# A shared six-slab ring, and a router with the distance table moved behind it, in a two-block transformer kernel

**Profiler page.** One profiled execution on the slowest core, in us unless ns is written; L12 is line 12 of the kernel. 1 busy time (PEld: TensorE's weight loads), 2 busy tenths in 40 slices (PEclk: granted clock), 3 DMA queues, 4 the chain that ended last, 5 costly groups with the idle time before them and its releaser, 6 DMA issues.

```text
span 3080.9 us, 34324 instructions
## 1 busy us (share of the span) xinstructions
PE 2892.0 (94%) x13334; PEld 2373.8 (77%) x13334; DVE 2063.1 (67%) x2910; ACT 1697.4 (55%) x2271; POOL 32.9 (1%) x55
## 2 busy tenths in 40 slices
PE   7998899999887999999999989989899999898998
PEld 6887688788765888888888868877778788776786
DVE  5576655556663898889888965478655454587553
ACT  5545254555532777777777754355454444555543
POOL 0000000000001000000000000000000000000000
PEclk9998899999987999999999989999999999999999
DMA  6443455454432999999999965544455555444453
GB/s 220 152 129 118 135 170 187 151 177 137 135 114 98 342 349 338 344 350 345 340 340 352 346 233 184 189 138 160 141 172 185 171 190 185 142 159 150 163 184 111
DMA packets 173657, 633.63 MB, mean 206 GB/s; under 512 B 19520, under 2 KB 19520, under 8 KB 173488
## 3 DMA queue, kind: packets, MB, share of 16 engines
q1 hardware_dynamic: 170752, 621.88, 59.1%
q0 software_dynamic: 2736, 9.49, 0.9%
HBM read 629.20 MB, written 2.10 MB: 205 GB/s over the span
## 4 chain that ended last, share of the span: by engine, by line
PE 85%; DVE 10%; ACT 3%; issue 1%; DMA 1%; SPq 0%; DVEq 0%; ACTq 0%; POOLq 0%
PE ps L1304 26%; PE ps L1306 25%; PE ps L1305 25%; DVE wlo L737 2%; PE ps L1416 2%; DVE CA L1180 2%; PE ps L1493 1%; PE ps L1540 1%; PE ps L1336 1%; PE ps L1403 0%; PE ps L1402 0%; DVE XN L905 0%; DVE Z L1267 0%; PE ps L1604 0%; DMA raw<-in_W 0%
## 5 line engine op out<-in xcount | busy, mean ns | idle before, releaser
L737 DVE TENSOR_TENSOR wlo<-raw,whi 128x1024 fp32r<-128x1024 f32 x1182 | 1395.4, 1222 | 553.0 <-ACT whi L301 542.4
L301 ACT ACTIVATE whi<-raw 128x1024 fp32r<-128x1024 f32 x1182 | 1199.4, 1058 | 600.5 <-PE ps L1306 542.7
L1304 PE MATMUL ps<-whi,XH 128*128 128x512 f32 (+1 forms) x2192 | 873.8, 399 | 42.6 <-DVE XL L755 17.7
L1305 PE MATMUL ps<-wlo,XH 128*128 128x512 f32 (+1 forms) x2192 | 859.1, 392 | 0.0
L1306 PE MATMUL ps<-whi,XL 128*128 128x512 f32 (+1 forms) x2192 | 859.1, 392 | 0.0
L1304 PEld LDWEIGHTS ps<-whi,XH 128*128 128x128 f32 x2192 | 418.9, 191 | 136.4 <-DVE XL L755 22.0
L1306 PEld LDWEIGHTS ps<-whi,XL 128*128 128x128 f32 x2192 | 418.0, 191 | 87.4
L1305 PEld LDWEIGHTS ps<-wlo,XH 128*128 128x128 f32 x2192 | 419.4, 191 | 82.7 <-issue 0.5
L1304 PE MATMUL ps<-whi,XEH 128*128 128x512 f32 x704 | 283.6, 403 | 1.4 <-DVE XEL L986 1.4
L1306 PE MATMUL ps<-whi,XEL 128*128 128x512 f32 x704 | 278.5, 396 | 0.0
L1305 PE MATMUL ps<-wlo,XEH 128*128 128x512 f32 x704 | 278.1, 395 | 0.0
(11 more groups left out here) (358 smaller groups left out, 2464.6 us busy)
## 6 DMA issues: line engine op xcount, KB each, us to landing
raw<-in_W SPq DMA_DIRECT2D x1182, 512.0 KB, 5.3
GP<-in_ffn_post_g POOLq DMA_DIRECT2D x4, 512.0 KB, 3.8
X<-in_x SPq DMA_DIRECT2D x1, 1024.0 KB, 5.0
skew<-RB POOLq DMA_DIRECT2D x4, 256.0 KB, 2.8
RB<-skew POOLq DMA_DIRECT2D x8, 128.0 KB, 2.4
GP<-in_mix_post_g POOLq DMA_DIRECT2D x2, 512.0 KB, 3.9
out<-X SPq DMA_DIRECT2D x1, 1024.0 KB, 4.0
mload<-in_cum_sums POOLq DMA_DIRECT2D x1, 768.0 KB, 8.7
```

What stands on the lines that cost most here:

```text
L301: act.activation(k.whi[:, slot, part], k.raw[:, slot, part], ACT.Copy).then_inc(*k.up("act_hi"))
L737: dve.tensor_tensor(k.wlo[:, slot, part], k.raw[:, slot, part], k.whi[:, slot, part], ALU.subtract).then_inc(*k.up("dve_lo"))
L1304: pe.matmul(ps, xh, k.whi[:, slot, cols], start=first, stop=False)
L1305: pe.matmul(ps, xh, k.wlo[:, slot, cols], start=False, stop=False)
```

**Timings so far.**

- time before, median of 3 runs: 3084.37 us (3081.85 to 3086.14)
- profiled execution: its own time, and its span: 3082.72 us, 3080.9 us
- busy TensorE matmul / weight load: 2892.0 us (94%) / 2373.8 us (77%)
- busy VectorE / ScalarE / GpSimd: 2063.1 us (67%) / 1697.4 us (55%) / 32.9 us (1%)
- read from HBM: 629.20 MB, 205 GB/s over the span
- the chain that ended last: PE 85%, DVE 10%, ACT 3%, issue 1%, DMA 1%

**Computes.**

```python
def moe_swiglu(h, router_w, w1, w3, w2):
    t = h.reshape(bsz * seq, d)
    logits = jnp.einsum('td,de->te', t, router_w).astype(jnp.float32)
    top_vals, top_idx = lax.top_k(logits, TOP_K)          # TOP_K = 2
    top_w = jax.nn.softmax(top_vals, axis=-1)
    gates = jnp.sum(jax.nn.one_hot(top_idx, N_EXPERTS) * top_w[..., None], axis=1)
    out = jnp.zeros_like(t)
    for e in range(N_EXPERTS):                            # 8, D_FF = 2816
        a = t @ w1[e]
        b = t @ w3[e]
        out = out + gates[:, e:e + 1] * ((jax.nn.silu(a) * b) @ w2[e])
    return out
...
        bias = rel_bias[t5_bucket(t_pos[None, :, None] - idx)]   # sparse_attention
```

**Modification.** The rests are written over the raw slabs: raw and wlo become one ring of six slabs, and a slot is loaded again when TensorE is done with the slab that was in it. whi keeps its ring of three. The tiles are laid out in another order in SBUF, and the router's tables get space of their own, so that they are loaded and split earlier. The distance matmuls and their copy move into the first expert, behind its first group. The routing on VectorE has fewer steps, in another order: selection first, the gained XN beside the prefix counts, the slots of the first expert, and only then gates, second positions and flag.

```diff
-        self.raw = self.sb("raw", [P, RING, SLAB])
+        r = self.overlays("region_w", RAW * SLAB, [("raw", [P, RAW, SLAB], F32)], [("wlo", [P, RAW, SLAB], F32R)])
+        self.raw, self.wlo = r["raw"], r["wlo"]
         self.whi = self.sb("whi", [P, RING, SLAB], F32R)
-        self.wlo = self.sb("wlo", [P, RING, SLAB], F32R)
...
+    def place_of(self):
+        return (self.n + self.shift) % RAW
...
# Sync.slabs
-            slot = self.slot()
+            slot = self.place_of()
+            if self.n >= RAW:
+                sp.wait_ge(k.of("pe_slab"), self.n - RAW + 1)
             for h in range(2):
                 part = slice(h * HALF, (h + 1) * HALF)
-                if self.n >= RING:
-                    sp.wait_ge(k.of("dve_lo"), 2 * (self.n - RING) + h + 1)
...
# Scalar.hi
-                act.wait_ge(k.of(f"land{slot}{h}"), 16 * (self.n // RING + 1))
-                act.activation(k.whi[:, slot, part], k.raw[:, slot, part], ACT.Copy).then_inc(*k.up("act_hi"))
+                act.wait_ge(k.of(f"land{at}{h}"), 16 * (self.n // RAW + 1))
+                act.activation(k.whi[:, slot, part], k.raw[:, at, part], ACT.Copy).then_inc(*k.up("act_hi"))
...
# Vector.lo
-                dve.tensor_tensor(k.wlo[:, slot, part], k.raw[:, slot, part], k.whi[:, slot, part], ALU.subtract).then_inc(*k.up("dve_lo"))
+                dve.tensor_tensor(k.wlo[:, at, part], k.raw[:, at, part], k.whi[:, slot, part], ALU.subtract).then_inc(*k.up("dve_lo"))
...
# Vector.first_max
-        self.step(dve.tensor_tensor(A, src, bc(m), ALU.is_equal))
-        self.step(dve.tensor_tensor(A, A, RI, ALU.mult))
+        for t in range(NT):
+            x = dve.scalar_tensor_tensor(out=A[:, t, :], in0=src[:, t, :], scalar=m[:, t:t + 1], in1=RI, op0=ALU.is_equal, op1=ALU.mult)
+        self.step(x)
...
# Vector.moe (router_tables and bias_rows, once here, run after the first and the second mixer)
+        dve.wait_ge(*k.at("e.n.rs"))
         dve.wait_ge(*k.at("e.lg"))
...
-        self.first_max(LG, M1, OH1, RI)
+        self.first_max(LG, M1, OH1)
         self.step(dve.scalar_tensor_tensor(out=B, in0=OH1, scalar=-BIG, in1=LG, op0=ALU.mult, op1=ALU.add))
-        self.first_max(B, M2, OH2, RI)
+        self.first_max(B, M2, OH2)
+        self.step(tt(SEL, OH1, OH2, ALU.add), "e.sel")
         self.step(tt(W2, M2, M1, ALU.subtract), "e.w2")
+        dve.wait_ge(*k.at("e.gb"))
+        for t in range(NT):
+            x = dve.scalar_tensor_tensor(out=k.XN[:, t, :], in0=k.X[:, t, :], scalar=rs[:, t:t + 1], in1=k.GB[:], op0=ALU.mult, op1=ALU.mult)
+        x.then_inc(*k.up("dve_step", "e.xn"))
+        dve.wait_ge(*k.at("e.cum"))
+        self.step(ts(A, ps[:, 5, 0:16].rearrange("p (t e) -> p t e", t=NT), 1.0, None, ALU.add))
+        self.step(tt(A, A, SEL, ALU.mult))
+        self.step(ts(POS, A, -1.0, None, ALU.add))
+        self.slots("x", 0, POS)
         dve.wait_ge(*k.at("e.w2e"))
...
# Tensor
+    def distances(self, g):
+        pe, k = self.eng, self.k
+        if g:
+            return
...
+        pe.wait_ge(*k.at("rbb"))
+        pe.wait_ge(*k.at("hot"))
+        pe.wait_ge(*k.at("e.flag"))
+        for h in range(4):
+            mm = pe.matmul(k.ps[:, 4 + h, :], rbb[:, h, :], k.bias_tmp[0:REL_BUCKETS, 4:4 + 2 * S], start=True, stop=True)
+        mm.then_inc(*k.up("pe_prod", "dist"))
...
# Tensor.experts
-            self.up(U, 1, None, (lambda t: self.scatter(T, e - 1, t)) if e else None)
+            self.up(U, 1, None, (lambda t: self.scatter(T, e - 1, t)) if e else self.distances if U == "x.e0" else None)
+            if U == "x.e0":
+                pe.wait_ge(*k.at("distc"))
...
# Tensor.moe
-        for h in range(4):
-            mm = pe.matmul(ps[:, 4 + h, :], rbb[:, h, :], k.bias_tmp[0:REL_BUCKETS, 4:4 + 2 * S], start=True, stop=True)
-        mm.then_inc(*k.up("pe_prod", "dist"))
         pe.wait_ge(*k.at("e.n3.l"))
         pe.wait_ge(*k.at("e.rws"))
-        pe.wait_ge(*k.at("distc"))
...
-        pe.wait_ge(*k.at("e.flag"))
         self.experts("x", GATE)
+        pe.wait_ge(*k.at("e.flag"))
```

More of the change, by code:

```diff
@@ L40 @@
 RING = 3
+RAW = 6
 LEAD = 2
@@ L114, in memory @@
     def memory(self):
-        self.raw = self.sb("raw", [P, RING, SLAB])
+        r = self.overlays("region_w", RAW * SLAB, [("raw", [P, RAW, SLAB], F32)], [("wlo", [P, RAW, SLAB], F32R)])
+        self.raw, self.wlo = r["raw"], r["wlo"]
         self.whi = self.sb("whi", [P, RING, SLAB], F32R)
-        self.wlo = self.sb("wlo", [P, RING, SLAB], F32R)
+        self.XH = self.sb("XH", [P, KT, S], F32R)
+        self.XL = self.sb("XL", [P, KT, S], F32R)
+        n = 9 * SEG
+        z = self.overlays("region_z", n, [("Z", [P, n], F32)], [
+            ("GH", [P, FT, S], F32R), ("GL", [P, FT, S], F32R),
+            ("SG", [P, 3, NT, S], F32), ("GN", [P, 3, NT, S], F32),
+        ], [
+            ("GH_", [P, FT, P], F32R), ("GL_", [P, FT, P], F32R),
+            ("SG_", [P, 3, S], F32), ("GN_", [P, 3, S], F32),
+            ("XEH", [P, KT, P], F32R), ("XEL", [P, KT, P], F32R),
+            ("PM", [P, NT, P], F32),
+            ("PT", [P, S], F32R),
+            ("YH", [P, D], F32R), ("YL", [P, D], F32R),
+            ("GB", [P, D], F32), ("mo", [P, 512], F32),
+        ], [
+            ("Z2", [P, 12 * NT * CW], F32),
+            ("HP", [P, 2, 30 + S], F32), ("CA", [P, 2, S], F32), ("CB", [P, 2, S], F32),
+            ("QT", [P, 2, S], F32), ("KTT", [P, 2, S], F32), ("QI", [P, 2, S], F32),
+            ("LG", [P, 4, S], F32), ("SCO", [P, 2, S], F32), ("WRK", [P, 2, S], F32), ("m8", [P, 16], F32),
+        ])
+        self.Z, self.GH, self.GL, self.SG, self.GN, self.GH_, self.GL_ = (z[n] for n in ("Z", "GH", "GL", "SG", "GN", "GH_", "GL_"))
+        self.SG_, self.GN_, self.XEH, self.XEL, self.PM, self.PT, self.YH = (z[n] for n in ("SG_", "GN_", "XEH", "XEL", "PM", "PT", "YH"))
+        self.YL, self.GB, self.mo, self.Z2, self.HP, self.CA, self.CB, self.QT = (z[n] for n in ("YL", "GB", "mo", "Z2", "HP", "CA", "CB", "QT"))
+        self.KTT, self.QI, self.LG, self.SCO, self.WRK, self.m8 = (z[n] for n in ("KTT", "QI", "LG", "SCO", "WRK", "m8"))
         self.X = self.sb("X", [P, NT, D])
         self.XN = self.sb("XN", [P, NT, D])
[L120 to L124, removed]
         b = self.overlays("region_b", 6816, [
@@ L150, in memory @@
         self.gvb, self.ones, self.ones1, self.mask_load, self.GP, self.bias_tmp = (b[n] for n in ("gvb", "ones", "ones1", "mask_load", "GP", "bias_tmp"))
[L152 to L174, removed]
@@ L175, in memory @@
-        self.KTT, self.QI, self.LG, self.SCO, self.WRK, self.m8 = (z[n] for n in ("KTT", "QI", "LG", "SCO", "WRK", "m8"))
+        self.ident = self.sb("ident", [P, P])
+        self.small = self.sb("small", [P, 192])
+        self.pcols = self.sb("pcols", [P, PCOLS])
+        self.RW, self.RWH, self.RWL = self.sb("RW", [P, KT, NE]), self.sb("RWH", [P, KT, NE], F32R), self.sb("RWL", [P, KT, NE], F32R)
+        self.iota_, self.iota, self.ltri = self.sb("iota_", [P, P]), self.sb("iota", [P, P]), self.sb("ltri", [P, 3, P])
@@ L223, in again @@
         kept = self.n
-        self.n, self.shift, self.limit = 0, MOE_BASE % RING, NE * FF_SLABS + LEAD
+        self.n, self.shift, self.limit = 0, MOE_BASE, NE * FF_SLABS + LEAD
         with self.k.aside("again_"):
@@ L294, in hi @@
                 return
-            slot = self.slot()
+            slot, at = self.slot(), self.place_of()
             if self.n >= RING:
@@ L480, in turn, with up @@
         act.activation(GH[:, 2 * g:2 * g + 2, :], src, ACT.Copy).then_inc(*k.up("act_split", f"{T}.gh{g}"))
-    def up(self, T, tiles, norm=None):
+    def up(self, T, tiles, norm=None, after_first=None):
         for g in range(FF_GROUPS):
             self.hi(2)
-            if 0 < g < FF_GROUPS - 1:
-                self.turn(T, g - 1, tiles)
-            elif g:
+            if g:
                 self.turn(T, g - 1, tiles)
             self.gate(T, g, tiles, norm)
+            if g < NT and after_first:
+                after_first(g)
     def down(self, T, tiles, between=None):
@@ L527, in place @@
             self.gathered(T, e + 1, j - 2)
+    def distances(self, g):
+        act, k = self.eng, self.k
+        if g:
+            return
+        act.wait_ge(*k.at("dist"))
+        act.activation(k.RB[:].rearrange("p t h l -> p (t h l)").rearrange("p (h l) -> p h l", h=4), k.ps[:, 4:8, :], ACT.Copy).then_inc(*k.up("act_step", "distc"))
     def experts(self, T):
@@ L535, in experts @@
             U = f"{T}.e{e}"
-            self.up(U, 1)
+            self.up(U, 1, None, self.distances if U == "x.e0" else None)
             self.down(U, 1, lambda j: self.place(T, e, j))
@@ L543, in moe @@
         self.norm_in("e.n", lambda i: k.pcols[:, LCOLS + 8 + i:LCOLS + 9 + i])
-        act.wait_ge(*k.at("dist"))
-        act.activation(k.RB[:].rearrange("p t h l -> p (t h l)").rearrange("p (h l) -> p h l", h=4), k.ps[:, 4:8, :], ACT.Copy).then_inc(*k.up("act_step", "distc"))
```

(84 more changed lines are left out.)

**Forecast.** The kernel was taken as bound by a serial chain around the router and by TensorE everywhere else. 3084.4 - 18.5 (router) + 3.6 (distance matmuls) + 0.5 (table) - 1 (ring) = 3069 us, range 3058 to 3077.

**After the run.** The kernel now needs 1.3% less time.

The changed kernel takes 3042.51 us (3041.52 to 3044.48) against 3084.12 us before: ratio 0.9866, 95% interval 0.9849 to 0.9883, 41.6 us faster.

The account below looks back on a forecast made before the run.

Parts of the forecast that it names:

- the deeper ring of slabs: Expert stretch: slot loads issued earlier by about one conversion; credited 1 us, as TensorE waits only 8.4 us for converted slabs.
- the first: Expert stretch, TensorE-bound: time taken out of the chain ahead comes off the end; time added to TensorE inside goes on.
- The low end of the range: Router: 3058 us, the case in which the earlier router matmuls keep the full clock.
- The router's chain: Serial chain ahead of the experts: earlier router matmuls, shorter selection and fewer steps before the slots save together 18.5 us.
- the removed pieces: Router: about 15.3 us before its matmuls, 2.6 in selection, about 0.9 after prefix counts, less some 0.3 for XN; 18.5.
- The end of the router's matmuls: Router: matmuls start near 948.8 instead of 964.1 us, about 15.3 us sooner, their 13.79 us length left alone.
- the 24 small VectorE instructions: Router, up to the selection: a stretch 5.30 us long shrinks to about half, saving 2.6 us.
- the steps behind the selection: Router, after the prefix counts: fewer steps before the slots save about 0.9 us; the XN multiplication costs some 0.3.
- The distance matmuls: Moved into the first expert, at full clock they add half of 7.19 us, 3.6 us.
- the table and the ring together: Expert stretch: distance matmuls add 3.6 us, the table's 2 MB round trip 0.5, the ring takes off 1.
- The stated way to the other side: Expert stretch: in-place subtraction a fifth slower makes VectorE the bound, about 3110 us; chance of a slower kernel 0.04.

**Why the prediction fell short.**

The forecast was 3069 us, 15 us faster; the change made it 41.6 us faster. The direction and the router were right, one cause was not seen, and one term, the deeper ring of slabs, was sized too small.

**The main cause was missed: the new layout in SBUF, the on-chip memory, lets two fifths of the matmuls that stream the slabs follow each other 5.5 ns sooner, worth 22.3 of the 41.6 us.** Of these 11,064 matmuls, 4488 take their weights from the work region (the experts' tokens XEH and XEL, the gated values GH and GL). In the kernel before, this region stood 32 bytes off the streamed slabs, modulo 256 bytes; in the changed one the offset is zero, and the distance from one matmul's start to the next falls from 233.2 to 227.7 ns. Moving the region in the changed kernel by 32 bytes, with nothing else changed, gave 3064.79 us, 22.3 us more; padding it in the kernel before so that the offset was zero, with old rings and old router, gave 3065.54 us against 3084.53; moving everything together by 32 bytes changed nothing (3042.45 us).

**The step that failed** was the first: that the expert stretch, in which TensorE is busy 801.32 of 801.50 us, could be changed only by what is taken out ahead of it or put into it. A busy share says that an engine is never without work, not that each piece is as short as it can be. The page before had the sign: matmuls of one shape, 128 x 128 weights and 512 columns of f32, took 392 ns with weights from XH and 395 with weights from XEH or GH, although XH's mean held the half-clock matmuls too. And the diff's other layout was read as bookkeeping. The low end of the range was kept for an earlier router at full clock; that did not come, the granted clock there stayed at 0.51.

**The router's chain was sized right.** The sum of the removed pieces was 18.5 us; the stretch from the mixer's last addition to the first expert matmul went from 51.92 to 33.51 us, 18.4 less. The end of the router's matmuls, which kept their 13.8 us, came 15.5 us earlier where 15.3 were forecast; the 24 small VectorE instructions in 5.30 us became a selection of 3.10 us, 2.2 us less against 2.6; the steps behind the selection got 0.7 us shorter, against a net 0.6 that the forecast took from no measurement.

**The distance matmuls cost what was forecast.** Half of 7.19 us, 3.6, was expected at full clock; they took 3.69.

**Without the faster matmuls the forecast holds.** With the region moved back by 32 bytes, which leaves the ring, the router and the table as changed, the kernel took 3064.79 us, inside the range of 3058 to 3077 us and 4 us from 3069. In its trace the router's stretch is again 18.4 us shorter than before, and the expert stretch 4.1 us longer (825.8 us), where the table and the ring together were to add 3.1.

**The ring was sized too small, and why is shown only in part.** Six slots in place of three were credited with 1 us, as TensorE waited only 8.4 us for converted slabs in the kernel before; the changed kernel with the old three slots took 3054.84 us, 12.3 more. The profiled execution of it, the fastest of four at 3050.40 us, lost 7.5 us in the expert stretch: 4.6 in the gate and up part of the first expert, into which the change had moved the distance table's transfers, and most of the rest after the last gate and up part. In the experts between, three slots kept pace with the faster matmuls. In the kernel before, with the offset made zero, its old rings and its table ahead of the experts, they did not: the expert stretch got only 4.4 and 8.8 us shorter in two traces, while with six slots the same offset shortened it by 17.3 us. So both the faster matmuls and the table's transfers give the deeper ring something to save. How the 12.3 us divide between them, and what the ring is worth beside the slower matmuls, was not measured.

**The stated way to the other side did not come.** It was that VectorE, writing the rests over the raw slabs, would subtract a fifth slower. The subtraction in place took 1221 ns against 1222.

A sentence of the Trainium skill bears on the cause: "TensorE: Matmul & The Clock Gate", section "Step-by-step: what each phase is for", says "Loading the next tile's weights doesn't steal SBUF read bandwidth from the running matmul." Here the distance of matmuls hangs on how weights and streamed operand stand to each other, 227.7 against 233.2 ns, so in this kernel the two reads do not look independent of each other. How one would hinder the other was not measured.

**What to carry to other kernels.**

Before a stage in which TensorE is always busy is called fixed, compare matmuls of one shape across the tiles that they read: two lengths for one shape point to the layout, and a few bytes of padding test it for almost nothing. Where weights and streamed operand are both read as fp32r, as these are, and the weights are loaded anew for each matmul, let the two start addresses in a partition differ by a multiple of 256 bytes, and when a diff reorders tiles, work out these offsets before and after. When an engine gets faster, ask at once whether what feeds it still keeps pace: here TensorE's 8.4 us of waits at the old speed gave no hint that taking the deeper ring away would cost 12.3 us at the new one.

**What the runs showed of the hardware.**

The distance of back-to-back matmuls (128 x 128 weights, 512 columns, both read as fp32r, the type to which the slabs are rounded, new weights each time) depends on the offset between weights and streamed operand modulo 256 bytes: 226 to 228 ns at 0 and 256, 232 to 234 ns at 32, 64, 96 and 128. Other offsets were not tried. Absolute place and absolute alignment did not matter: 227.7 ns with everything 32 bytes further, and 227.7 with the work region low or high in SBUF. Plain f32 matmuls showed little of it: those that gather the experts' tokens (weights XN, streamed PM, 128 columns), whose offset went from 32 to 0 with the change, stood 111 ns apart before and 110 after (medians).

"SBUF — State Buffer" of the Trainium skill, section "Specifications (TRN2)", gives cachelines of 16 bytes. All starts here are multiples of 32, alike by that measure, and the measured difference is there at 128 bytes and gone again at 256, so it is another effect.

The distance matmuls started 853 ns apart before, in a stretch with a granted clock of 0.50 (the lower level, 1.2 GHz), ahead of which TensorE had been idle for 9 us. They started 429 ns apart after, at 1.00 (2.4 GHz), in the midst of the first expert's matmuls: half as long, as the forecast had it.
